# Last modulation block moved ahead of the second down-projection block, and the last four down rows used as whole fp32 stationary tiles

### Which function is being tuned?

```python
mod = (c_act @ w_mod[l] + b_mod[l]).reshape(bsz, N_MOD, d)
shift1, scale1, gate1 = mod[:, 0], mod[:, 1], mod[:, 2]
shift2, scale2, gate2 = mod[:, 3], mod[:, 4], mod[:, 5]

h = modulate(rmsnorm(x, g_mix[l]), shift1, scale1)
z = h @ w_in[l]
...
x = x + gate1[:, None, :] * (merged @ w_o[l])

h = modulate(rmsnorm(x, g_ffn[l]), shift2, scale2)
ab = h @ w_13[l]
a, b = ab[..., :D_FF], ab[..., D_FF:]
x = x + gate2[:, None, :] * ((jax.nn.silu(a) * b) @ w_2[l])
return rmsnorm(x, g_final)
```

### What does the change do?

The stream becomes: first down block, last mod block, second down block. The second down block has only nine split pieces (rows 0 to 17). Its last four rows (18 to 21) are loaded as slabs of two, one and one rows, and are used as they are: after the combine of the nine pieces, which now writes its four 128x64 results to four PSUM banks and leaves the sums open, `down_whole` adds 16 fp32 matmuls with a 128x128 tile of the weight as the stationary operand and the 64 tokens of `hidden` as the moving one. The residual takes each of the four tiles when its last matmul is done. The slabs of the mod block and of rows 0 to 15 have four rows (1 MB). The rstd is spread by one matmul of its column, broadcast, with an identity scaled by sqrt(1024), in place of a diagonal built on DVE; all three norms use it. The second half of the output is stored from ACT's queue, and one multiplication by `g_final` is ahead of the last residual.

```diff
 STREAM += [("split", 4), ("mod", 8)] + [("split", _b) for _b in range(5, B_WO)]
 STREAM += [("mod", 9), ("split", B_WO), ("split", B_WO + 1), ("mod", 10)]
 
-STREAM += [("split", _b) for _b in range(B_UP, B_END)] + [("mod", LAST_MOD)]
+STREAM += [("split", _b) for _b in range(B_UP, B_DOWN + 1)] + [("mod", LAST_MOD), ("split", B_DOWN + 1)]
+
+
+WHOLE = KF - 4
 
 
 def row_tiles(kind, b):
...
 
 def pieces(b):
 
-    return [(k, KP) for k in range(0, row_tiles("split", b), KP)]
+    return [(k, KP) for k in range(0, WHOLE if b == B_END - 1 else row_tiles("split", b), KP)]
 
 
 def slab_starts(kind, b):
 
-    return list(range(0, row_tiles(kind, b), KP if (kind, b) in STREAM[-2:] else KS))
+    starts = list(range(0, row_tiles(kind, b), KS))
+    if (kind, b) == ("split", B_END - 1):
+        starts = [k for k in starts if k < WHOLE] + [WHOLE, WHOLE + 2, WHOLE + 3]
+    return starts
 
 
 def build(nc, d):
...
         comb = [ps[2], ps[3]]
         direct = [ps[4], ps[5], ps[4], ps[5]]
         side, norm = ps[6], ps[7]
+        down = [ps[2], ps[4], ps[5], ps[6]]
         gate_s, gate_rows = side[:, 0:256], side[:, 256:512]
         pool_p, pool_y = side[:, 0:256], side[:, 256:512]
         conv_z = side[:, 0:KW * HALO]
...
                 else:
                     src = d["w_2"][b - B_DOWN, :, k * NB:(k + rows) * NB]
                 sp.dma_start(raw[:, n % RING, k % KS * NB:(k % KS + rows) * NB], src).then_inc(s_land[n % RING], 16)
-            for q in range(2):
-                sp.wait_ge(s_out, q + 1)
-                at_q = slice(q * KW, (q + 1) * KW)
-                sp.dma_start(d["out"][:, at_q, :], res[:, at_q, :]).then_inc(s_store, 16)
+            sp.wait_ge(s_out, 1)
+            sp.dma_start(d["out"][:, 0:KW, :], res[:, 0:KW, :]).then_inc(s_store, 16)
             sp.wait_ge(s_store, 32)
 
         @block.gpsimd
...
             nc.gpsimd.memset(half[:, :], -0.5).then_inc(s_fill, 1)
             nc.gpsimd.memset(ident[:, :], 0.0).then_inc(s_ident, 1)
             nc.gpsimd.memset(stack[:, :], 0.0).then_inc(s_ident, 1)
-            pool.wait_ge(s_ident, 2)
-
-            for i, (dst, first) in enumerate(((ident, 0), (stack, 0), (stack, OWN))):
+            nc.gpsimd.memset(ident_root[:, :], 0.0).then_inc(s_ident, 1)
+            pool.wait_ge(s_ident, 3)
+
+            for i, (dst, first, one) in enumerate(((ident, 0, 1.0), (stack, 0, 1.0), (stack, OWN, 1.0),
+                                                   (ident_root, 0, float(D) ** 0.5))):
                 if first:
 
-                    pool.wait_ge(s_ident, 2 + i)
-                nc.gpsimd.affine_select(out=dst[:, :], in_=dst[:, :], compare_op=ALU.not_equal, fill=1.0, base=-first,
+                    pool.wait_ge(s_ident, 3 + i)
+                nc.gpsimd.affine_select(out=dst[:, :], in_=dst[:, :], compare_op=ALU.not_equal, fill=one, base=-first,
                                         pattern=[[-1, dst.shape[1]]], channel_multiplier=1).then_inc(s_ident, 1)
             pool.wait_ge(s_fill, 2)
             steps = 0
...
                     split_hi(b, i)
                     for step, *args in todo.get((b, i), ()):
                         step(*args)
+            act.wait_ge(s_out, 2)
+            act.dma_start(d["out"][:, KW:KD, :], res[:, KW:KD, :]).then_inc(s_store, 16)
 
         @block.vector
         def _(dve):
...
                                                in1=ident[0:n, 0:n], op0=ALU.add, op1=ALU.mult,
                                                accum_out=sq_sum[0:n, :]).then_inc(s_sq, 1)
 
-            def root_diagonal(i, n):
-                dve.wait_ge(s_root, i + 1)
-                nc.vector.tensor_scalar(diag[0:n, 0:n], ident[0:n, 0:n], rstd[0:n, 0:1], float(D) ** 0.5,
-                                        ALU.mult, ALU.mult)\
-                    .then_inc(s_diag, 1)
-
             def rooted(i, n, tiles_n=KD):
 
                 dve.wait_ge(s_rows, i + 1)
...
                 dve.wait_ge(s_comb, b + 1)
                 for i in range(KW):
                     k = q * KW + i
-                    ins = nc.vector.scalar_tensor_tensor(out=dst[:, k, :], in0=tiles(comb[b % 2][:, 0:256])[:, i, :],
+                    if b == B_END - 1:
+                        dve.wait_ge(s_down, i + 1)
+                    of = down[i][:, 0:OWN] if b == B_END - 1 else tiles(comb[b % 2][:, 0:256])[:, i, :]
+                    ins = nc.vector.scalar_tensor_tensor(out=dst[:, k, :], in0=of,
                                                          scalar=modc[:, gate, k:k + 1], in1=src[:, k, :],
                                                          op0=ALU.mult, op1=ALU.add)
                     ins.then_inc(done, 1)
...
                 link(nc.vector.tensor_tensor(h2, x1, cols(a2[:, :]), ALU.mult))
                 square_sums(1, OWN)
                 split_lo(B_UP, 0)
-                root_diagonal(1, OWN)
                 split_lo(B_UP, 1)
                 parts = [slice(q * KW, (q + 1) * KW) for q in range(2)]
                 for at_q in parts:
...
 
             dve.wait_ge(s_c, 2)
             mod_tiles(0)
-            dve.wait_ge(s_ident, 5)
+            dve.wait_ge(s_ident, 7)
             square_sums(0, TOK)
             mod_tiles(1)
-            root_diagonal(0, TOK)
             dve.wait_ge(s_vec, 16)
             mod_columns(0)
             mod_tiles(2)
...
             todo[B_UP - 1, 3] = [(take, B_UP - 2)]
             todo[B_DOWN, 4] = [(take, B_DOWN - 1)]
             todo[B_END - 1, 3] = [(take, B_DOWN)]
-            todo_mod = {6: [(mod_columns, 2), (pooled_copy,)], 7: [(pool_scaled,)], 8: [(conv,), (mod_columns, 3)]}
+            todo_mod = {6: [(mod_columns, 2), (pooled_copy,)], 7: [(pool_scaled,)], 8: [(conv,), (mod_columns, 3)],
+                        LAST_MOD: [(mod_columns, 5, KW, KD)]}
             for kind, b in STREAM:
                 if kind == "split":
                     for i in range(len(pieces(b))):
...
                     ffn_input()
                     mod_tiles(b, 2, MOD_TILES)
                     mod_columns(5, 0, KW)
-                elif kind == "mod" and FIRST_MOD <= b < LAST_MOD:
+                elif kind == "mod" and FIRST_MOD <= b:
                     mod_tiles(b)
                     for step, *args in todo_mod.get(b, ()):
                         step(*args)
 
-            mod_tiles(LAST_MOD)
-            mod_columns(5, KW, KD)
+            out_weighted(0, KW)
             take(B_END - 1)
+            square_sums(2, OWN)
             out_weighted(KW, KD)
-            square_sums(2, OWN)
-            out_weighted(0, KW)
-            root_diagonal(2, OWN)
             for q in range(2):
                 at_q = slice(q * KW, (q + 1) * KW)
                 nc.vector.tensor_tensor(res[:, at_q, :], res[:, at_q, :], rooted(2, OWN, KW), ALU.mult).then_inc(s_out, 1)
...
 
             def root_to_rows(i, n):
 
-                pe.wait_ge(s_diag, i + 1)
-                nc.tensor.matmul(root_rows[:, 0:n], ones[0:n, :], diag[0:n, 0:n], start=True, stop=True)\
-                    .then_inc(s_rows, 1)
+                pe.wait_ge(s_root, i + 1)
+                nc.tensor.matmul(root_rows[:, 0:n], rstd[0:n, 0:1].broadcast_to([n, P]), ident_root[0:n, 0:n],
+                                 start=True, stop=True).then_inc(s_rows, 1)
 
             def direct_product(i):
 
...
                 if b >= 2:
 
                     pe.wait_ge(*taken(b - 2))
+                last = b == B_END - 1
                 for i in range(NB // P):
-                    ins = nc.tensor.matmul(comb[b % 2][:, i * OWN:(i + 1) * OWN], halves[:, b % 2, i * P:(i + 1) * P],
-                                           stack[:, :], start=i == 0,
-                                           stop=i == NB // P - 1)
+                    dst = down[i][:, 0:OWN] if last else comb[b % 2][:, i * OWN:(i + 1) * OWN]
+                    ins = nc.tensor.matmul(dst, halves[:, b % 2, i * P:(i + 1) * P], stack[:, :],
+                                           start=last or i == 0, stop=not last and i == NB // P - 1)
                 ins.then_inc(s_comb, 1)
+
+            def down_whole():
+
+                b = B_END - 1
+                for k in range(WHOLE, KF):
+                    pe.wait_ge(*landed("split", b, k))
+                    for i in range(NB // P):
+                        ins = nc.tensor.matmul(down[i][:, 0:OWN], weight("split", b, k)[:, i * P:(i + 1) * P],
+                                               hidden[:, k // 2 % 2, k % 2, :], start=False, stop=k == KF - 1)
+                        if k == KF - 1:
+                            ins.then_inc(s_down, 1)
 
             def gating():
                 pe.wait_ge(s_mask, 1)
...
                 nc.tensor.matmul(c_rows[q][:, :], ones[0:1, :], c_row[:, q * NB:(q + 1) * NB], start=True, stop=True)\
                     .then_inc(s_cb, 1)
             token_products(0, TOK, x_t)
+            pe.wait_ge(s_ident, 7)
             root_to_rows(0, TOK)
```

(5 more changed lines are left out.)

### What does the profiler show before the change?

One profiled execution on the slowest core, in us unless ns is written; L12 is line 12 of the kernel. 1 busy time (PEld: TensorE's weight loads), 2 busy tenths in 40 slices (PEclk: granted clock), 3 DMA queues, 4 the chain that ended last, 5 costly groups with the idle time before them and its releaser, 6 DMA issues.

```text
span 301.9 us, 2669 instructions; the slowest of 8 cores (299.6 to 301.9 us)
## 1 busy us (share of the span) xinstructions
PE 220.4 (73%) x862; PEld 158.4 (52%) x862; DVE 227.5 (75%) x320; ACT 150.6 (50%) x195; POOL 14.9 (5%) x25
## 2 busy tenths in 40 slices
PE   1611098697987957399988539659999999878762
PEld 0410045255463555278866428437888887645441
DVE  0568726647286488989776698899999999888784
ACT  1100145060330616378874523735989899786620
POOL 1000101000012000100004000100000000000000
PEclk9975569599885875668888757858888899999985
DMA  6999999999999999999999999999999999999941
GB/s 193 299 326 357 334 331 347 345 333 355 351 310 320 348 346 331 350 345 343 343 340 346 329 322 339 334 335 353 343 347 338 322 345 344 336 320 301 335 178 35
DMA packets 15282, 97.00 MB, mean 321 GB/s; under 512 B 1826, under 2 KB 2339, under 8 KB 4644
## 3 DMA queue, kind: packets, MB, share of 16 engines
q1 hardware_dynamic: 15268, 96.83, 95.2%
HBM read 96.56 MB, written 0.26 MB: 321 GB/s over the span
## 4 chain that ended last, share of the span: by engine, by line
issue 36%; DMA 28%; PE 22%; DVE 10%; SPq 3%; ACT 1%; POOL 0%; POOLq 0%; DVEq 0%; ACTq 0%
DMA raw<-in_w_in 18%; PE bank L762 11%; DMA raw<-in_w_mod 10%; PE bank L726 6%; PE bank L775 4%; DVE w_lo L497 3%; DVE raw L454 2%; SPq L293 1%; SPq L263 1%; DVE part L572 1%; DVE gate_bias L526 1%; POOL rstd L328 0%; ACT w_hi L369 0%; DVE merged L572 0%; DVE merged L576 0%
## 5 line engine op out<-in xcount | busy, mean ns | idle before, releaser
L497 DVE TENSOR_TENSOR w_lo<-raw,w_hi 128x1024 fp32r<-128x1024 f32 x118 | 141.9, 1233 | 40.9 <-ACT w_hi L369 40.2
L369 ACT ACTIVATE w_hi<-raw 128x1024 fp32r<-128x1024 f32 x118 | 120.9, 1052 | 77.7 <-DMA raw<-in_w_in 58.1
L762 PE MATMUL bank<-w_hi,h_hl 128*128 128x512 f32 x168 | 78.5, 467 | 22.2 <-DVE w_lo L497 19.1
L762 PE MATMUL bank<-w_lo,h_hl 128*128 128x512 f32 x168 | 74.2, 441 | 0.0
L454 DVE SCALAR_TENSOR_TENSOR raw<-raw,c_act 128x1024 f32<-128x1024 f32 x48 | 57.3, 1240 | 14.2 <-ACT c_act L353 10.8
L762 PEld LDWEIGHTS bank<-w_hi,h_hl 128*128 128x128 f32 x168 | 37.2, 222 | 34.3 <-issue 22.1
L726 PE MATMUL bank<-raw,h 128*128 128x512 f32 x64 | 38.5, 770 | 22.5 <-DMA raw<-in_w_in 22.5
L762 PEld LDWEIGHTS bank<-w_lo,h_hl 128*128 128x128 f32 x168 | 37.6, 224 | 6.9 <-issue 0.5
L726 PEld LDWEIGHTS bank<-raw,h 128*128 128x128 f32 x64 | 15.5, 249 | 43.3 <-issue 38.1
L775 PEld LDWEIGHTS bank<-stack,halves 128*128 128x128 f32 x232 | 34.8, 218 | 3.7 <-ACT halves L383 1.1
L775 PE MATMUL bank<-stack,halves 128*128 128x64 f32 x232 | 33.4, 295 | 0.7 <-ACT halves L383 0.7
(11 more groups left out here) (102 smaller groups left out, 122.6 us busy)
## 6 DMA issues: line engine op xcount, KB each, us to landing
raw<-in_w SPq DMA_DIRECT2D x27, 1024.0 KB, 23.7
raw<-in_w_in SPq DMA_DIRECT2D x24, 1024.0 KB, 29.4
raw<-in_w_mod SPq DMA_DIRECT2D x22, 1024.0 KB, 28.2
raw<-in_w_p SPq DMA_DIRECT2D x6, 1024.0 KB, 30.0
raw<-in_w SPq DMA_DIRECT2D x12, 512.0 KB, 21.2
raw<-in_w_o SPq DMA_DIRECT2D x4, 1024.0 KB, 29.8
raw<-in_w_mod SPq DMA_DIRECT2D x4, 512.0 KB, 15.9
x_t<-in_x SPq DMA_DIRECT2D x1, 512.0 KB, 10.4
```

Source lines behind the costliest of these rows:

```text
L369: nc.scalar.activation(w_hi[:, (p - 1) % SPLIT_RING, 0:rows * NB], weight("split", b, k, rows), ACT.Copy)\
L497: nc.vector.tensor_tensor(w_lo[:, at_i, 0:rows * NB], weight("split", b, k, rows), w_hi[:, at_i, 0:rows * NB].bitcast(fp32), ALU.subtract) ...
L762: ins = nc.tensor.matmul(total[b % 2][:, :], stationary(b, k0 + k), w[:, at_i, k * NB:(k + 1) * NB], start=i == 0 and k == 0 and w is w_hi ...
```

### How fast was the old version?

| | us |
|---|---|
| time before, median of 3 runs | 304.1 (302.94 to 305.57) |
| span of the profiled execution, slowest core (core 0) | 301.9 |
| spans of the 8 cores in it | 299.6 to 301.9 |
| PE busy | 220.4 (73%) |
| DVE busy | 227.5 (75%) |
| ACT busy | 150.6 (50%) |
| DMA read | 96.56 MB, 321 GB/s over the span |
| share of the DMA queue q1 | 95.2% of 16 engines' span |

### Did it help?

Slower: a run takes 1.5% more time than it did.

| | before | changed |
|---|---|---|
| time, median | 304.12 us | 309.04 us |
| lowest and highest of 4 runs | 302.94 to 305.57 | 307.37 to 311.81 |
| ratio, with its 95% interval | | 1.015 (1.0122 to 1.0179) |
| time of the profiled execution, and its span | time not kept, span 301.9 | 309.15, span 307.4 |
| spans of the 8 cores in it | 299.6 to 301.9 | 302.4 to 307.4 |

The changed kernel is slower by 1.5%, or 4.6 us, where 306.1 us was forecast, with a range of 302.0 to 308.5 us. The ratio leaves out the run of 311.81 us, in which the cores of one die had a lower granted clock and took longer. Both kernels move the same 97.00 MB, and in both the DMA engines have little left to do from about 290 us on; the last slabs land between 290.3 and 293.7 us. What changed is what lands last, and what has to follow it.

The account below looks back on a forecast made before the run. The weight stream was taken to bound the kernel up to the last down block; behind it, the final product starts 2.7 us later, small gains return 0.7 us: +2.0 us, 306.1 us, range 302.0 to 308.5 us.

Parts of the forecast that it names:

- the start of the last product: Ninth split piece of the second down block: its product was to start near 290.5 us, as before the change.
- The first half: Stream ahead of the ninth split piece: 2 MB more lie ahead of it than at 284.53 us in the kernel before.
- The second half: Product of the ninth split piece: despite the extra bytes, it was to start near 290.5 us, as before.
- The DVE work of the mod block: DVE after 272 us: four mod products and nine pieces, some 15 to 16 us, end no sooner than about 289.
- The whole matmuls: PE behind the combine ending near 293.8 us: 16 in a row cost 4.0 to 6.6 us, ending near 299.
- The small gains: Tail: norms 0.4 us shorter without the diagonal; larger slabs, second store queue and shorter norms may give back 0.7 us.
- from the end of the whole matmuls to the final product: Tail: last residual tile and token product 0.7 us, then square sums, power and spread about 1.9 us.
- The route to a faster kernel that the prediction named: Tail: ninth product at 289 us and full clock through the whole matmuls; final product near 298.5, time 303.1 us.

### Why was the prediction right in its direction and wrong in its size?

The forecast was 306.1 us, 2.0 us over the kernel before, with a range of 302.0 to 308.5 us; it gave 0.50 to a time within 1% of before and 0.35 to one slower by over 1%. The changed kernel took 309.0 us. The step that failed is the start of the last product, which the forecast left where it was and which came 3.5 us later.

**The main cause.** The stream of weights sets the pace until about 290 us, so when a block's data lands depends on how many bytes stand ahead of it (the loads of this stretch are issued 12 us and more before they land). Before the change, the last piece that needs the long way (ACT rounds it, DVE splits it, PE multiplies it, ACT copies the sum, PE combines it) was followed by 2 MB of the mod block. With the mod block moved ahead, it is followed only by the 1 MB of the whole rows. It therefore lands later: ACT starts it at 289.1 us instead of 286.6, and its product ends at 293.6 instead of 290.3 (medians of the eight cores). The move alone, made in the kernel before, gave a ratio of 1.0135 (1.0103 to 1.0167). The changed kernel with only this move undone gave 1.0023 (0.9998 to 1.0049), where the changed kernel had 1.015. With the move but all rows split, and so no whole matmul, the ratio was 1.0112 (1.0078 to 1.0146): the move is most of the loss, and the whole rows add about 0.4% (the intervals of 1.0112 and 1.015 overlap).

**The law behind it, over all variants.** With 3, 2, 1 and 0 MB of the stream left behind the last split piece, ACT started that piece at 283.0, 286.6, 289.1 to 289.3, and 291.7 to 292.6 us. That is 2.4 to 3.6 us for each MB, and at the 320 to 350 GB/s of most slices of the profile a MB takes 3.0 to 3.3 us. (The values come from two chips on which the kernel before differs by 1.1 us.) The size of the slabs, the only other thing varied there that could move a landing, shifted it by 0.2 us.

**What the prediction said of that step, and why it failed.** It argued that the ninth piece would have 2 MB more ahead of it than before, and that its product would start near 290.5 us, where the last product started before. The first half was right: ACT started the ninth piece at 283.0 us before and at 289.1 us after (medians), 6.1 us later. The second half was the mis-sized term. In the kernel before, ACT started that piece at 284.53 us on the slowest core; 2 MB at about 340 GB/s are 6.2 us, which gives 290.7 for ACT's start. But the product follows ACT's start by 2.4 us (288.00 to 290.38 for the last piece), so the same numbers give 293.1 us, not 290.5: the forecast's figure fits the start of ACT's work on the piece and not that of its product. Measured, as the median of the cores, the last product started 3.5 us later and ended 3.3 us later, where 0.1 was forecast. That is more than the whole miss of 2.6 us (4.6 us by the ratio, against the 2.0 forecast), and the other terms together took some of it back.

**What is left of those 3.3 us.** ACT's start of the last piece moved by 2.4 us; the other 0.8 us lie between that start and the end of the product (3.6 us before, 4.4 us after, and 5.0 us on the slowest core). There the landing no longer decides: in the changed kernel DVE splits the last pieces back to back, and its last split follows the one ahead without a gap on all eight cores. It is late for two reasons that the traces show side by side. It waited 0.2 to 1.2 us for the combine of the first down block, which it did not wait for before, and PE was late with that combine because it worked at a granted clock of 0.50 behind its gap of about 7 us. And slabs of four rows hand over two pieces at a time: with slabs of two rows the 4.4 us were 3.6 again, though the time was no better (1.0172, with 1.0123 to 1.0222). No run parts the clock from the slabs, so how the 0.8 us divide is open.

**The DVE work of the mod block.** The prediction made a bound of it: four mod products and nine pieces, some 15 to 16 us behind 272 us, and so a ninth piece no sooner than about 289 (the sum as it stands gives 287 to 288). DVE ended the ninth piece at 292.1 us on the median core; the bound did not bind. With the four products cut to 8 elements each, the ratio stayed at 1.0158 (1.0125 to 1.0192), and DVE waited for landings instead, 4.62 us for the first down rows on that kernel's slowest core. Moving work off a tail that was 3.5 us long (from the end of the last product to the residual) had looked like the gain; the bytes that moved with it were what counted.

**The whole matmuls.** The prediction had them start only after the combine, in a row, on the path, at 4.0 to 6.6 us. The mechanism was right and the price came out a little under the range: 3.74 us on each of the eight cores, all at the full clock. That it was the full clock was not sure: with slabs of two rows, one core took 5.56 us for the same matmuls, partly at the lower clock, which is well inside the range. With 12 of the 16 left out, the ratio fell from 1.0158 (of the run with the short mod products, on the same chip) to 1.0061, 2.9 us, close to their 2.8 us share. So this term, whose middle was 5.3 us, was 1.6 us too high and hid part of the first error.

**What they replaced.** From the end of the last product to the residual there were 3.5 us before, held by DVE's mod products (four in a row behind the last split, to 293.5 us on the median core), and 4.8 us after: +1.3 us. With the mod block last again the whole matmuls (288.67 to 292.4 us) ran beside DVE's wait and work, and cost nothing, but gained nothing either: the last product ended at 286.9 us, 3.4 us sooner than before, and the mod products still ended at 294.66 us on the slowest core and held the residual. They did so because the mod block's slabs land last in that order.

**The small gains.** From the residual to the final product the changed kernel takes 2.9 us on every core, where the kernel before took 3.5 to 3.7 us, without the diagonal on DVE and with one multiplication moved ahead; part of it is the clock, as the matmul that spreads the rstd took 0.43 us instead of 0.69 on every core. The prediction had 2.6 us from the end of the whole matmuls to the final product; it was 2.4 us. It had another 0.7 us for the slabs, the second store queue and the norms. Of that little came: from the final product to the end of the span it went from 3.10 to 2.96 us on the median core, and the larger slabs gave nothing that shows, as with slabs of two rows the ratio was 1.0172 (1.0123 to 1.0222), beside 1.015.

**The route to a faster kernel that the prediction named** had two conditions, a ninth product at 289 us and a full clock through the whole matmuls. The second was met, the first was missed by 3.5 us on the median core, where the ninth product started at 292.5.

What was not tried: the whole matmuls ahead of the last products, between the pieces, where PE has gaps; the order with the mod block last with its slabs back at two rows; and something that keeps PE busy, and its clock up, through the gap that the mod block's loads leave. Whether any of them beats the kernel before is open.

### What carries over to other kernels?

In a kernel bound by its stream of weights, price a new order of the stream by bytes: ask of the data with the longest way from landing to output how many MB are loaded behind it, and charge each MB taken away from there (here 2.4 to 3.6 us) before counting what the moved work saves. What should land last is what has the shortest way to the end; here the mod block, whose last slab landed at 291.8 us and whose last product on DVE ended at 293.5 us (medians before), was a better last arrival than a split piece with ACT, DVE, PE, ACT, PE and 16 matmuls behind it. And follow a landing through every engine up to the event that the sum uses: the 2.4 us between ACT's start and the product are nearly as much as this forecast's miss of 2.6 us.

### What did the runs show of the hardware?

The clock followed the gap. On core 4 of the changed kernel PE was idle for 7.06 us while the mod block's bytes came in (6.6 to 7.8 us on the eight cores), and the granted clock fell in that gap and came back only later. The table of windows for that core (start and end, length, busy time and count of PE, PEld, DVE, ACT, POOL, granted clock, DMA share, GB/s) shows it:

```profile
275.00:279.00 4.00, 1.48 (x6) 0.67 (x4) 3.93 (x8) 0.00 (x0) 0.00 (x0) 1.00 1.00 363
279.00:283.00 4.00, 0.00 (x0) 0.00 (x0) 1.90 (x4) 1.99 (x2) 0.00 (x0) 0.80 0.98 331
283.00:287.00 4.00, 3.46 (x8) 2.81 (x9) 3.23 (x4) 2.83 (x5) 0.00 (x0) 0.50 0.94 317
287.00:291.00 4.00, 3.68 (x18) 2.92 (x17) 3.04 (x7) 2.85 (x4) 0.00 (x0) 0.85 0.60 218
291.00:295.00 4.00, 4.00 (x22) 2.81 (x23) 4.00 (x4) 1.77 (x2) 0.00 (x0) 1.00 0.07 25
```

0.50 is the 1.2 GHz level and 1.00 the 2.4 GHz level. In 283 to 287 us the matmuls with 512 columns took 0.63 us each instead of 0.40, and the combine of the first down block 1.55 us instead of 1.10. Then PE was busy nearly without a gap, and the clock stayed full through the 3.74 us of whole matmuls, where the kernel before was at 0.50 from 294 us on (core 0). The Trainium skill, "TensorE: Matmul & The Clock Gate", section "What's actually happening", states that the clock has only these two levels and is set by how busy the engine has been; this trace agrees (0.50 in one window, 1.00 in others, and values between where a window holds both).

A whole fp32 matmul with 64 columns took 0.234 us (3.74 us for 16), and each is recorded as two instructions, with a weight load of 0.193 us on each. So a whole row of four such matmuls took 0.94 us of PE, while a split row took two matmuls with 512 columns that start 0.23 us apart, 0.46 us: splitting costs ACT and DVE time but halves that of PE. The Trainium skill, "FP8 and Floating Point Precision", section "TensorE Precision Notes", states that true FP32 takes four passes through the array. Four passes of 64 columns at 2.4 GHz would be about 0.107 us, an estimate by that page; the measured 0.234 us is over twice that, so the passes alone do not set the time, and the measurement decides.
